# MoBA attention in a hybrid decoder block: the product with V written head-dimension first, the softmax denominator summed beside it

## The chip, the cores and the metric

One Trainium2 chip, all 8 of its cores. Each core runs the same program on its own data: core c handles batch entry c // 2 and one half of that entry's 4096 positions. The cores don't exchange anything. The metric is the device time in microseconds (us) of the slowest core, from a single launch.

The engines named in the profile: PE is TensorE (matrix products, into PSUM banks of 128 partitions x 512 float32), PEld its weight loads, ACT is ScalarE, DVE is VectorE, POOL is GpSimd, SP is SyncE. POOL and SP also issue the DMA transfers.

## What is computed

The whole block is an RMS norm, one input projection, two parallel branches (an HGRN2 recurrence and a block-sparse attention called MoBA), gated sum, output projection and a SwiGLU FFN. The change touches the attention branch alone. Per head, cut to what matters:

```python
# q, k: RMS-normalised per head; 8 heads of 128; blocks of 256 keys
gate = einsum('bhqd,bhnd->bhqn', q, mean(k over each block))
_, sel = top_k(where(n < current block, gate, -inf), 3)
logits = q . k * Dh**-0.5 + relative bias      # own block (causal) and the 3 selected past blocks
p = softmax(logits, axis=-1)
out = einsum('bhqs,bhsd->bhqd', p, v)
```

The kernel doesn't gather the selected blocks. It forms the scores of a query with every key up to its own block and adds -30000 to those of blocks that aren't selected, so that their exponentials are zero.

## The kernel before

The program is written as one list of operations, each with an engine and the names it reads and writes. `Sched.emit` (L37) keeps the order of the list within each engine: an engine's instructions run in exactly the order in which the code adds them, and each waits by semaphores for the operations of other engines on which it depends. On all engines but PE an operation also waits for earlier operations of its own engine on which it depends. A barrier stands between stages, and nothing is started before it.

The stages on each core are: norm and transpose of 4096 positions (to 85 us), the attention (85 to 1251 us), the HGRN2 recurrence, the gated branch products, the output projection with the second norm, and the FFN. Each core computes K and V for 4096 positions (the 2048 of its own half and 2048 ahead of them) and outputs for its own 2048 queries.

The attention runs head by head, 8 times:

1. Loads: three weight slices of this head (Wk3, Wq3, Wv3, 256 KB each) and a bias table (Bt), as four DMA issues on POOL (L222 is the helper's line for every DMA). All four tiles exist twice, by head parity `p`, so that POOL can issue the loads for a head while the one before it is computed.
2. Projections: 12 jobs of 8 matmuls (L229), each with a square on ACT (L394), a product with a matrix of ones on PE (L396) that sums over partitions, Ln and Exp on ACT (L398, L400: the power -1/2), and a scaling on DVE (L402).
3. Gates and V: L441 to L486, with V projected at L428 and copied into `Vaug` at L432. `Vaug` holds 32 key tiles of 128 keys x 130, and column 128 is set to one.
4. Four query groups of 512 queries. Group g has `nkt` key tiles of 128 keys: 20, 24, 28 and 32, together 104 a head and 832 over the 8 heads. For each key tile j:
   - `qk_op` (L542) writes the transposed scores, keys on partitions and 512 queries along, into PSUM bank j % 2: one matmul with K as the stationary side and a second one that adds the mask. The last four tiles of each group are on the diagonal: they start at column 0, 128, 256 and 384 (`lo`) and have three to six narrower matmuls.
   - `exp_op` (L549) takes the exponential on ACT from that bank into `PT`, bf16, three buffers in turn.
   - `pv_op` (L558) multiplies with V. It is added one tile late, so that PE's order is QK(j+1), PV(j), QK(j+2), PV(j+1).

   Here `pv_op` makes four matmuls. Each takes 128 columns of `PT` (128 queries) as the stationary side and the 129 columns of `Vaug` as the moving side. So bank 2 + i collects, for 128 queries on the partitions, 128 output dimensions and in column 128 the sum of the exponentials, the denominator.

   At the end of a group, for i in 0 to 3: a reciprocal of column 128 on DVE (L580), a copy scaled by it on ACT (L584), and a transpose on PE (L589) into bank 6. A last copy on ACT (L594) puts the 128 x 512 result, head dimension on partitions, into `attT`.

The next group's or the next head's operations stand behind these in every engine's order.

Of the kernel before, what the change touches and what calls it, by code (L numbers as in the profile page):

```python
# [7 lines left out]
F32 = mybir.dt.float32  # L8
BF16 = mybir.dt.bfloat16
AF = mybir.ActivationFunctionType  # L10
ALU = mybir.AluOpType
# [167 lines left out]
def build_program(stop_after=None, taps=(), heads=None):  # L179
    nc = bass.Bass("TRN2", target_bir_lowering=False)  # L180
    s = Sched()
# [29 lines left out]
    out = dout("out", [NOWN, D])  # L211
# [7 lines left out]
    PS = [stack.enter_context(nc.psum_tensor(f"ps{i}", [128, 512], F32)) for i in range(8)]  # L219
# [19 lines left out]
    ident = sb("ident", [128, 128], BF16)  # L239
    ones_bf = sb("ones_bf", [128, 128], BF16)  # L240
# [5 lines left out]
    attT = sb("attT", [128, H, NOWN], BF16)  # L246
# [107 lines left out]
    selt = ar.alloc([128, 4, 16], F32)  # L354
    PT = [ar.alloc([128, 512], BF16) for _ in range(3)]
    rden = ar.alloc([128, 4], F32)
    att_tm = [ar.alloc([128, 128], BF16) for _ in range(2)]

    s.add("sp", dma(gq_s, qg.rearrange("o d -> d o")), w=["gq_s"], dma=True)
    s.add("sp", dma(gk_s, kg.rearrange("o d -> d o")), w=["gk_s"], dma=True)  # L360
# [13 lines left out]
    for hi_, h in enumerate(heads):  # L374
# [119 lines left out]
        for g in range(4):  # L494
            c0 = 8 + 2 * g
            nkt = 2 * c0 + 4
            qc0 = g * 512

            def classify(n, r_, i, c0=c0):
                qb_, qi = c0 + i // 2, i % 2  # L500
                if n > qb_:
                    return "SKIP"
                if n == qb_:
                    if r_ == qi:
                        return "DIAG"
                    return "OFF" if r_ < qi else "SKIP"
                if n == qb_ - 1 and r_ == 1 and qi == 0:
                    return "NEAR"
                return "FAR"

            def qk_op(j, g=g, qc0=qc0, p=p):
                n, r_ = j // 2, j % 2
                cls = [classify(n, r_, i) for i in range(4)]
                lo = min(i for i in range(4) if cls[i] != "SKIP")
                assert all(c != "SKIP" for c in cls[lo:])
                bank = j % 2
                st = PS[bank]
                terms = [(lo * 128, 512, KT[:, j * 128:(j + 1) * 128], QT[:, qc0 + lo * 128:qc0 + 512])]
                i = lo
                while i < 4:  # L520
                    if cls[i] == "FAR":
                        k = i
                        while k < 4 and cls[k] == "FAR":
                            k += 1
                        terms.append((i * 128, k * 128, oneh[:, n * 128:(n + 1) * 128],
                                      maskTb[:, qc0 + i * 128:qc0 + k * 128]))
                        i = k
                        continue
                    if cls[i] == "NEAR":
                        terms.append((i * 128, (i + 1) * 128, oneh[:, n * 128:(n + 1) * 128],  # L530
                                      maskT0[:, qc0 + i * 128:qc0 + (i + 1) * 128]))
                        terms.append((i * 128, (i + 1) * 128, ident[:], Bt[p][:, 1, :]))
                    elif cls[i] == "DIAG":
                        terms.append((i * 128, (i + 1) * 128, ident[:], Bt[p][:, 0, :]))
                    elif cls[i] == "OFF":
                        terms.append((i * 128, (i + 1) * 128, ident[:], Bt[p][:, 1, :]))
                    i += 1

                def fn(pe):
                    last = None  # L540
                    for ti_, (a, b_, l, r2) in enumerate(terms):
                        last = pe.matmul(st[:, a:b_], l, r2, start=(ti_ == 0), stop=(ti_ == len(terms) - 1))  # L542
                    return last
                s.add("pe", fn, r=[("KT", j // 4), ("QT", g), ("maskT0", g), ("maskTb", g), ("Bt", p), "oneh", "ident"],
                      w=[("ps", bank)])
                return lo, bank

            def exp_op(j, lo, bank, pt):
                s.add("act", lambda e: e.activation(out=PT[pt][:, lo * 128:512], in_=PS[bank][:, lo * 128:512],  # L549
                                                    func=AF.Exp), r=[("ps", bank)], w=[("PT", pt)])  # L550

            def pv_op(j, lo, pt, c0=c0):
                last_js = [2 * (c0 + i // 2) + (i % 2) for i in range(4)]

                def fn(pe):
                    last = None
                    for i in range(lo, 4):
                        last = pe.matmul(PS[2 + i][:, 0:129], PT[pt][:, i * 128:(i + 1) * 128], Vaug[:, j, 0:129],  # L558
                                         start=(j == 0), stop=(j == last_js[i]))
                    return last  # L560
                s.add("pe", fn, r=[("PT", pt), ("V", j // 4), "Vaug1"], w=[("ps", 2 + i) for i in range(lo, 4)])

            DA = 99
            prev = None
            for j in range(nkt):
                lo, bank = qk_op(j)
                pt = pt_ctr % 3
                pt_ctr += 1
                exp_op(j, lo, bank, pt)
                if prev is not None and DA >= 2:  # L570
                    pv_op(*prev)
                prev = (j, lo, pt)
            if DA < 2:
                break
            pv_op(*prev)
            if DA < 3:
                break
            for i in range(4):
                a = i % 2
                s.add("dve", lambda e, i=i: e.reciprocal(out=rden[:, i:i + 1], in_=PS[2 + i][:, 128:129]),  # L580
                      r=[("ps", 2 + i)], w=[("rden", i)])
                if DA < 4:
                    continue
                s.add("act", lambda e, i=i, a=a: e.activation(out=att_tm[a], in_=PS[2 + i][:, 0:128],  # L584
                                                              func=AF.Copy, scale=rden[:, i:i + 1]),
                      r=[("ps", 2 + i), ("rden", i)], w=[("att_tm", a)])
                if DA < 5:
                    continue
                s.add("pe", lambda pe, i=i, a=a: pe.transpose(out=PS[6][:].bitcast(BF16)[:, 512 + i * 128:512 + (i + 1) * 128],  # L589
                                                              in_=att_tm[a], identity=ident[:]),  # L590
                      r=[("att_tm", a), "ident"], w=[("ps6b", i)])
            if DA < 6:
                break
            s.add("act", lambda e, g=g, h=h: e.activation(out=attT[:, h, g * 512:(g + 1) * 512],  # L594
                                                          in_=PS[6][:].bitcast(BF16)[:, 512:1024], func=AF.Copy),
                  r=[("ps6b", i) for i in range(4)], w=[("attT", h, g)])
            if DA < 7:
                break

    for nm_, t_ in (("KT", KT), ("QT", QT), ("Vaug", Vaug), ("maskT0", maskT0), ("maskTb", maskTb), ("attT", attT[:])):  # L600
        if nm_ in tap_aps:
# [597 lines left out]
```

How the kernel before makes its waits and increments, by code:

```python
            def body(eng):  # L112
                waited = {}
                for i in per_eng[eng_name]:
                    op = ops[i]
                    waits = []
                    for d in sorted(op["deps"]):
                        dop = ops[d]
                        if dop["eng"] == "pe" and eng_name == "pe" and not dop["dma"]:
                            continue
                        waits.append(dop["sig"])
                    if op["dma"] and op["prev"][1] > 0:
                        waits.append(op["prev"])
                    for sem, val in waits:
                        key = id(sem)
                        if waited.get(key, 0) >= val:
                            continue
                        waited[key] = val
                        eng.wait_ge(sem, val)
                    ins = op["fn"](eng)
                    sem, val = op["sig"]
                    ins.then_inc(sem, 16 if op["dma"] else 1)
                for slot in range(self.NDMA):
                    name = f"d_{eng_name}_{slot}"
                    if name in sems:
                        n = (dcnt[eng_name] - slot + self.NDMA - 1) // self.NDMA
                        if n > 0:
                            eng.wait_ge(sems[name], 16 * n)
```

## Time and profile before

| what | value |
|---|---|
| time, median of 2 runs | 3040.64 us (3038.62 to 3042.65) |
| time of the profiled execution | 3039.89 us |
| its span, slowest core (core 2) | 3038.3 us (cores 3021.3 to 3038.3) |
| share of the span busy | PE 77%, ACT 44%, PEld 41%, DVE 33%, POOL 14% |
| granted TensorE clock, mean | 0.917 to 0.921 on the eight cores |
| attention stage on core 2 | from 86 us to 1251 us |

Read the table so: the span is what the trace covers, from the first to the last instruction, and 1.6 us of the measured time lie outside it. The shares are means over stages with different limits, so that 33% for DVE doesn't say how free DVE is inside the attention stage; it does next to nothing there. The granted clock is a share of 2.4 GHz and takes one of two values at any moment, 1.0 or 0.5.

### The profile page before, as it was taken

What the parts mean: (1) busy time and instruction counts of PE and PEld (TensorE: products, weight loads), DVE (VectorE), ACT (ScalarE), POOL (GpSimd) and SP (SyncE); (2) the same over time, 40 slices, a digit from 0 to 9 for tenths busy, and PEclk for the clock granted to TensorE, in tenths of its full rate; (3) what the DMA queues carried; (4) which work ended last, traced back from release to release, by engine and by line L of the source; (5) the groups of instructions that cost most, each with busy time, mean ns of one, the idle gap of its engine ahead of it and who ended that gap; (6) DMA issues with size and microseconds to landing.
All of it is one profiled execution on the core that took longest, in us unless ns stands there. A gap on an engine that the chain in (4) does not pass through costs nothing.

```text
span 3038.3 us, 49603 instructions; the slowest of 8 cores (3021.3 to 3038.3 us)
## 1 busy us (share of the span) xinstructions
PE 2338.8 (77%) x16257; PEld 1246.5 (41%) x16257; DVE 1005.3 (33%) x2092; ACT 1347.9 (44%) x2445; POOL 417.5 (14%) x561
## 2 busy tenths in 40 slices
PE   3688888888888888666666666666677756999999
PEld 2345454444454535333434433433233322444443
DVE  4302020202121121266666666666111123333311
ACT  7476767676666666444444444444111112111100
POOL 4200000000000000122232232223222211111100
PEclk9999999999999999888888888787899988999999
DMA  7301010101010000301101110100322255343743
GB/s 220 44 5 12 2 13 1 13 2 12 2 12 2 1 1 2 29 1 15 15 1 15 15 10 6 15 1 1 28 28 28 28 139 135 36 42 36 89 126 108
DMA packets 165034, 97.90 MB, mean 32 GB/s; under 512 B 140176, under 2 KB 147104, under 8 KB 164784
## 3 DMA queue, kind: packets, MB, share of 16 engines
q0 software_dynamic: 145168, 43.07, 14.3%
q1 hardware_dynamic: 19616, 51.66, 5.6%
q8 instruction: 137, 2.24, 0.3%
q14 instruction: 113, 0.93, 0.1%
HBM read 120.99 MB, written 16.78 MB: 45 GB/s over the span
## 4 chain that ended last, share of the span: by engine, by line
PE 42%; ACT 20%; DVE 14%; issue 12%; DMA 10%; POOL 1%; SPq 1%; ACTq 1%; DVEq 0%; POOLq 0%
PE ps L229 21%; ACT arena L549 7%; PE ps L542 6%; PE ps L558 6%; PE ps L428 4%; DMA hT_pre<-out 4%; DVE arena L872 3%; DMA arena<-x_own 3%; DVE arena L745 2%; ACT arena L398 2%; ACT arena L394 2%; DVE arena L743 1%; DVE arena L760 1%; DMA arena<-w_branch_hg 1%; DVE arena L748 1%
## 5 line engine op out<-in xcount | busy, mean ns | idle before, releaser
L229 PE MATMUL ps<-hT_own,arena 128*128 128x512 bf16 x3200 | 766.0, 395 | 58.2 <-DVE arena L729 46.3
L549 ACT ACTIVATE arena<-ps 128x512 bf16<-128x512 f32 (+1 forms) x832 | 472.9, 573 | 187.0 <-PE ps L542 161.9
L229 PEld LDWEIGHTS ps<-hT_own,arena 128*128 128x128 bf16 x3200 | 313.8, 101 | 449.6 <-issue 126.8
L542 PE MATMUL ps<-arena 128*128 128x512 bf16 (+3 forms) x1664 | 475.1, 365 | 0.0
L558 PE MATMUL ps<-arena 128*128 128x129 bf16 x3136 | 314.7, 220 | 90.2 <-ACT arena L549 85.6
L558 PEld LDWEIGHTS ps<-arena 128*128 128x128 bf16 x3136 | 195.4, 97 | 366.3 <-issue 353.8
L580 DVE RECIPROCAL arena<-ps 128x1 f32<-128x1 f32 x128 | 21.5, 168 | 728.1 <-ACT arena L549 426.1
L1093 ACT ACTIVATE hT_pre<-ps 128x512 f32<-128x512 f32 x88 | 52.5, 597 | 260.8 <-PE ps L229 260.8
L229 PE MATMUL ps<-hT_pre,arena 128*128 128x512 bf16 x512 | 147.3, 443 | 26.4 <-DMA arena<-w_in 26.4
L764 ACT ACTIVATE arena<-arena 128x512 bf16<-128x512 f32 x64 | 40.3, 630 | 232.2 <-DVE arena L760 232.2
L542 PEld LDWEIGHTS ps<-arena 128*128 128x128 bf16 x1664 | 136.3, 99 | 9.9 <-issue 0.5
L229 PE MATMUL ps<-arena 128*128 128x512 bf16 x448 | 112.2, 400 | 21.8 <-DMA arena<-w_out 21.8
L402 DVE SCALAR_TENSOR_TENSOR arena<-ps,arena 128x512 bf16<-128x512 f32 x96 | 72.1, 751 | 170.4 <-ACT arena L400 169.1
L229 PE MATMUL ps<-ohgT,arena 128*128 128x512 bf16 x256 | 73.5, 439 | 69.1 <-DMA arena<-w_branch_hg 69.1
L991 ACT ACTIVATE arena<-ps 128x512 f32<-128x512 f32 x32 | 19.1, 597 | 212.0 <-PE ps L229 212.0
L1095 DVE SCALAR_TENSOR_TENSOR hT_pre<-hT_pre,ps 128x512 f32<-128x512 f32 x88 | 60.5, 688 | 158.5 <-ACT hT_pre L1093 158.5
L881 POOL CAST arena<-arena 128x128 bf16<-128x128 f32 x128 | 47.7, 373 | 436.6 <-DVE arena L872 433.9
L222 POOL DMA_DIRECT2D arena<-w_in x72 | 63.9, 904 | 302.7 <-PE ps L396 172.9
L822 PE MATMUL ps<-ident,arena 128*128 128x128 bf16 x256 | 31.1, 258 | 93.9 <-ACT arena L764 93.9
L995 DVE SCALAR_TENSOR_TENSOR arena<-arena,ps 128x512 f32<-128x512 f32 x32 | 22.0, 688 | 228.2 <-ACT arena L991 228.2
L872 DVE SCALAR_TENSOR_TENSOR arena<-arena,ps 128x128 f32<-128x128 f32 x256 | 88.5, 346 | 27.0 <-PE ps L858 4.3
L229 PEld LDWEIGHTS ps<-hT_pre,arena 128*128 128x128 bf16 x512 | 54.4, 110 | 98.8 <-issue 61.5
(160 smaller groups left out, 3305.5 us busy)
## 6 DMA issues: line engine op xcount, KB each, us to landing
arena<-w_in POOLq DMA_DIRECT2D x72, 256.0 KB, 7.8
arena<-x_own SPq DMA_DIRECT2D x32, 512.0 KB, 4.4
arena<-x_pre SPq DMA_DIRECT2D x16, 512.0 KB, 5.0
out<-arena SPq DMA_DIRECT2D x16, 512.0 KB, 2.9
hT_pre<-out SPq DMA_DIRECT2D x32, 256.0 KB, 3.2
out<-hT_pre SPq DMA_DIRECT2D x32, 256.0 KB, 2.3
arena<-w_ffn_gate POOLq DMA_DIRECT2D x22, 256.0 KB, 4.3
arena<-w_ffn_up POOLq DMA_DIRECT2D x22, 256.0 KB, 5.3
```

Source lines behind the costliest of these rows:

```text
L222: return lambda e: e.dma_start(out=o, in_=i)
L229: last = pe.matmul(out_ap, l, r_, start=(i == 0), stop=(i == n - 1))
L394: s.add("act", lambda e: e.activation(out=sq3[q], in_=pa[:], func=AF.Square), r=[("ps", ba)], w=[("sq3", q)])
L398: s.add("act", lambda e: e.activation(out=rs3[q], in_=pbk[:], func=AF.Ln, scale=1.0 / DH, bias=EPS), r=[("ps", bb)], w=[("rs3", q)])
L402: s.add("dve", lambda e: e.scalar_tensor_tensor(out=dst, in0=pa[:], scalar=gcol, in1=rs3[q], op0=ALU.mult, op1=ALU.mult), r=[("ps", ba), ( ...
L428: last = pe.matmul(PS[bk][:, i * 128:(i + 1) * 128], hT(kt, t0, 128), Wv3[p][:, kt, :], start=(kt == 0), stop=(kt == 7))
L542: last = pe.matmul(st[:, a:b_], l, r2, start=(ti_ == 0), stop=(ti_ == len(terms) - 1))
L549: s.add("act", lambda e: e.activation(out=PT[pt][:, lo * 128:512], in_=PS[bank][:, lo * 128:512], func=AF.Exp), r=[("ps", bank)], w=[("PT" ...
L558: last = pe.matmul(PS[2 + i][:, 0:129], PT[pt][:, i * 128:(i + 1) * 128], Vaug[:, j, 0:129], start=(j == 0), stop=(j == last_js[i]))
L745: sa("D2", "dve", lambda e: e.tensor_tensor_scan(out=bc, data0=resetm, data1=L2, initial=0.0, op0=ALU.mult, op1=ALU.add), r=[("L2", q), "r ...
L872: sa("CH", "dve", lambda e, i=i, sfi=sfi, nsf=nsf: e.scalar_tensor_tensor(out=S_f[nsf], in0=S_f[sfi], scalar=ebl[q][:, i:i + 1], in1=PS[6] ...
L1095: s.add("dve", lambda e, q=q, b0=b0: e.scalar_tensor_tensor(out=sg5[q], in0=th5[q], scalar=1.0, in1=PS[b0][:], op0=ALU.add, op1=ALU.mult), ...
```

## The change

In the loop over key tiles, PV becomes one matmul: V (128 keys x 128) is the stationary side, and all 512 (or the last 384, 256 or 128) columns of `PT` the moving side. The result lies with the head dimension on partitions and 512 queries along in a single bank, 2 for even and 3 for odd groups. The column of ones in `Vaug` is no longer read. Instead DVE adds each `PT` into a float32 sum `PTsum` (the first tile of a group is copied).

At the end of a group POOL rounds `PTsum` to bf16, PE multiplies it with the matrix of ones (which sums over the partitions and leaves the sum in every partition of bank 4), ACT takes Ln and then Exp with scale -1, in place of a reciprocal, and DVE multiplies bank 2 or 3 by that into `attT`. The reciprocals, scaled copies, transposes and the last copy are gone.

```diff
-    att_tm = [ar.alloc([128, 128], BF16) for _ in range(2)]
+    PTsum = [ar.alloc([128, 512], F32) for _ in range(2)]
+    PTs_bf = ar.alloc([128, 512], BF16)
+    rdenf = ar.alloc([128, 512], F32)
...
-            def pv_op(j, lo, pt, c0=c0):
-                last_js = [2 * (c0 + i // 2) + (i % 2) for i in range(4)]
-
-                def fn(pe):
-                    last = None
-                    for i in range(lo, 4):
-                        last = pe.matmul(PS[2 + i][:, 0:129], PT[pt][:, i * 128:(i + 1) * 128], Vaug[:, j, 0:129],
-                                         start=(j == 0), stop=(j == last_js[i]))
-                    return last
-                s.add("pe", fn, r=[("PT", pt), ("V", j // 4), "Vaug1"], w=[("ps", 2 + i) for i in range(lo, 4)])
+            fs = g % 2
+            ob = 2 + fs
+
+            def pv_op(j, lo, pt, nkt=nkt, fs=fs, ob=ob):
+                s.add("pe", lambda pe: pe.matmul(PS[ob][:, lo * 128:512], Vaug[:, j, 0:128], PT[pt][:, lo * 128:512],
+                                                 start=(j == 0), stop=(j == nkt - 1)),
+                      r=[("PT", pt), ("V", j // 4)], w=[("ps", ob)])
+                if j == 0:
+                    s.add("dve", lambda e: e.tensor_copy(out=PTsum[fs], in_=PT[pt]),
+                          r=[("PT", pt)], w=[("PTsum", fs)])
+                else:
+                    s.add("dve", lambda e: e.tensor_tensor(out=PTsum[fs][:, lo * 128:512], in0=PTsum[fs][:, lo * 128:512],
+                                                           in1=PT[pt][:, lo * 128:512], op=ALU.add),
+                          r=[("PT", pt), ("PTsum", fs)], w=[("PTsum", fs)])
...
-            for i in range(4):
-                a = i % 2
-                s.add("dve", lambda e, i=i: e.reciprocal(out=rden[:, i:i + 1], in_=PS[2 + i][:, 128:129]),
-                      r=[("ps", 2 + i)], w=[("rden", i)])
...
+            s.add("pool", lambda e, fs=fs: e.tensor_copy(out=PTs_bf, in_=PTsum[fs]), r=[("PTsum", fs)], w=["PTs_bf"])
+            s.add("pe", lambda pe: pe.matmul(PS[4][:], ones_bf[:], PTs_bf, start=True, stop=True),
+                  r=["PTs_bf", "ones_bf"], w=[("ps", 4)])
+            s.add("act", lambda e: e.activation(out=rdenf, in_=PS[4][:], func=AF.Ln), r=[("ps", 4)], w=["rdenf"])
+            s.add("act", lambda e: e.activation(out=rdenf, in_=rdenf, func=AF.Exp, scale=-1.0), r=["rdenf"], w=["rdenf"])
+            s.add("dve", lambda e, g=g, h=h, ob=ob: e.tensor_tensor(out=attT[:, h, g * 512:(g + 1) * 512], in0=PS[ob][:],
+                                                                    in1=rdenf, op=ALU.mult),
+                  r=[("ps", ob), "rdenf"], w=[("attT", h, g)])
```

PE at the end of the first group of a head, before (L542 is the scores, L558 PV, L589 the transposes; `ps` is PSUM, `arena` every SBUF tile of the stage):

```order
L558 MATMUL ps<-arena 128x129 x3
L542 MATMUL ps<-arena 128x128
L542 MATMUL ps<-arena,ident 128x128
L558 MATMUL ps<-arena 128x129 x3
L589 MATMUL ps<-ident,arena 128x128 x4
L542 MATMUL ps<-arena 128x512 x4
L558 MATMUL ps<-arena 128x129 x4
```

And after the change, where the scores are L544, PV is L558 and the product with ones L580:

```order
L558 MATMUL ps<-arena 128x384
L544 MATMUL ps<-arena 128x128
L544 MATMUL ps<-arena,ident 128x128
L558 MATMUL ps<-arena 128x256
L558 MATMUL ps<-arena 128x128
L580 MATMUL ps<-arena,ones_bf 128x512
L544 MATMUL ps<-arena 128x512 x4
```

The product with ones stands where the four transposes stood, and the next group's first scores still stand behind it.

POOL's own order from the loads of head 0 on, before. Each four rows (or three in one, and a table) are the loads of one head:

```order
L222 DMA arena<-w_in 128x8x128 x3
L222 DMA arena<-btab 128x256
L222 DMA arena<-w_in 128x8x128 x3
L222 DMA arena<-btab 128x256 [waits d_pool_0]
L222 DMA arena<-w_in 128x8x128 [waits d_pool_1,c_pe_0]
L222 DMA arena<-w_in 128x8x128 [waits d_pool_2,c_pe_0]
L222 DMA arena<-w_in 128x8x128 [waits d_pool_3,c_pe_0]
L222 DMA arena<-btab 128x256 [waits d_pool_4,c_pe_0]
```

And after the change, where L579 is the rounding of `PTsum`:

```order
L222 DMA arena<-w_in 128x8x128 x3
L222 DMA arena<-btab 128x256
L579 CAST arena<-arena 128x512 [waits c_dve_0]
L579 CAST arena<-arena 128x512 [waits c_pool_0,c_pe_0,c_dve_0] x3
L222 DMA arena<-w_in 128x8x128 x3
L222 DMA arena<-btab 128x256 [waits d_pool_0]
L579 CAST arena<-arena 128x512 [waits c_pool_0,c_pe_0,c_dve_0] x4
L222 DMA arena<-w_in 128x8x128 [waits d_pool_1]
```

Four casts of each head now stand between its loads and those of the next head, and each cast waits for DVE.

## Rows read from the trace of the kernel before

**Rows 1.** The page, groups: busy us, mean ns, idle us of the engine, what ended most.

```profile
L549 ACT ACTIVATE arena<-ps 128x512 bf16<-128x512 f32 (+1 forms) x832 | 472.9, 573 | 187.0 <-PE ps L542 161.9
```

**Rows 2.** Timeline, two key tiles of a steady stretch: start us, length us, engine, line.

```profile
206.05 1.26 ACT L549 ACTIVATE arena<-ps 128x512 bf16<-128x512 f32 x2 [0.40 <-PE ps L542]
...
206.79 0.39 PE L558 MATMUL ps<-arena 128*128 128x129 bf16 x4 [0.18 <-ACT arena L549]
...
207.01 0.59 PE L542 MATMUL ps<-arena 128*128 128x512 bf16 x2
```

**Rows 3.** Timeline, end of head 0's first group and start of its second.

```profile
168.93 1.16 ACT L549 ACTIVATE arena<-ps 128x512 bf16<-128x512 f32 x2 [0.35 <-PE ps L542]
...
170.38 0.67 ACT L549 ACTIVATE arena<-ps 128x256 bf16<-128x256 f32 x2 [0.29 <-PE ps L542]
...
172.65 1.02 PE L542 MATMUL ps<-arena 128*128 128x512 bf16 x4
172.90 0.60 ACT L594 ACTIVATE attT<-ps 128x512 bf16<-128x512 bf16 x1 [0.46 <-PE ps L589]
173.40 1.08 ACT L549 ACTIVATE arena<-ps 128x512 bf16<-128x512 f32 x2
```

**Rows 4.** Timeline of DVE in the HGRN2 stage: L745 waits for the row ahead.

```profile
1401.96 0.69 DVE L743 TENSOR_TENSOR arena<-arena 128x512 f32<-128x512 f32 x1 [0.86 <-ACT arena L741]
1402.76 1.23 DVE L745 TENSOR_TENSOR_SCAN arena<-arena 128x512 f32<-128x512 f32 x1
```

**Rows 5.** DVE groups by form, whole run: busy us, mean ns.

```profile
L781 DVE TENSOR_TENSOR arena<-arena 128x512 f32<-128x512 f32 x32 | 24.9, 777 | 0.0
L845 DVE TENSOR_TENSOR arena<-arena,ps 128x512 bf16<-128x512 bf16 x32 | 22.0, 688 | 3.7 <-DVE arena L841 0.5
L791 DVE TENSOR_TENSOR arena<-arena 128x256 f32<-128x256 f32 x32 | 13.6, 425 | 0.1
```

**Rows 6.** POOL: one-input operations (ns min/median/max), then groups by form.

```profile
L274 POOL TENSOR_SCALAR arena<-arena x32: 187/376/1069, 10.9 to 81.2; 128x1 f32<-128x1 f32 x32
...
L881 POOL CAST arena<-arena x128: 286/293/624, 1308.7 to 2126.6; 128x128 bf16<-128x128 f32 x128
...
L1001 POOL TENSOR_TENSOR arena<-arena 128x512 bf16<-128x512 f32 x32 | 40.3, 1260 | 235.0 <-DVE arena L998 235.0
```

**Rows 7.** Timeline of projection jobs: product with ones, Ln, Exp, square, product with ones.

```profile
109.77 0.38 PE L396 MATMUL ps<-arena,ones_bf 128*128 128x512 bf16 x1 [0.32 <-ACT arena L394]
...
110.24 0.60 ACT L398 ACTIVATE arena<-ps 128x512 f32<-128x512 f32 x1 [0.62 <-PE ps L396]
110.93 0.63 ACT L400 ACTIVATE arena<-arena 128x512 f32<-128x512 f32 x1
111.47 0.58 ACT L394 ACTIVATE arena<-ps 128x512 bf16<-128x512 f32 x1
...
112.19 0.38 PE L396 MATMUL ps<-arena,ones_bf 128*128 128x512 bf16 x1 [0.16 <-ACT arena L394]
```

**Rows 8.** Timeline, first loads of the HGRN2 stage and the first matmuls behind them.

```profile
1255.72 7.04 POOL L222 DMA_DIRECT2D arena<-w_in  x8
...
1262.87 3.51 PE L229 MATMUL ps<-hT_pre,arena 128*128 128x512 bf16 x8 [9.02 <-DMA arena<-w_in]
```

**Rows 9.** The loads from w_in in the attention stage: issue to landing.

```profile
DMA to landing us min/median/max: 4.3/5.2/16.8
```

**Rows 10.** Timeline: a load of head 2 during head 0, and the start of head 1.

```profile
122.62 0.89 POOL L222 DMA_DIRECT2D arena<-w_in  x1 [20.56 <-PE ps L396]
...
246.90 3.61 PE L229 MATMUL ps<-hT_pre,arena 128*128 128x512 bf16 x16
```

**Rows 11.** Stretches: two groups of 24 tiles, then 3.6 us at 1262.8 us; the value ahead of the last two is PEclk.

```profile
746.40:765.20 18.80, 16.38 (x143) 8.54 (x141) 0.34 (x2) 13.69 (x26) 0.00 (x0) 1.00 0.00 1
603.20:623.30 20.10, 17.87 (x143) 9.45 (x141) 0.34 (x2) 13.66 (x26) 0.00 (x0) 0.92 0.00 1
...
1262.80:1266.40 3.60, 3.53 (x12) 1.35 (x13) 0.00 (x0) 0.00 (x0) 0.17 (x1) 0.53 1.43 126
```

More of the change, by code:

```diff
@@ L550, in exp_op @@
                                                     func=AF.Exp), r=[("ps", bank)], w=[("PT", pt)])
-            def pv_op(j, lo, pt, c0=c0):
-                last_js = [2 * (c0 + i // 2) + (i % 2) for i in range(4)]
-                def fn(pe):
-                    last = None
-                    for i in range(lo, 4):
-                        last = pe.matmul(PS[2 + i][:, 0:129], PT[pt][:, i * 128:(i + 1) * 128], Vaug[:, j, 0:129],
-                                         start=(j == 0), stop=(j == last_js[i]))
-                    return last
-                s.add("pe", fn, r=[("PT", pt), ("V", j // 4), "Vaug1"], w=[("ps", 2 + i) for i in range(lo, 4)])
-            DA = 99
+            fs = g % 2
[11 more added lines that the diff above has]
+                          r=[("PT", pt), ("PTsum", fs)], w=[("PTsum", fs)])
             prev = None
@@ L569, in build_program @@
                 exp_op(j, lo, bank, pt)
-                if prev is not None and DA >= 2:
+                if prev is not None:
                     pv_op(*prev)
                 prev = (j, lo, pt)
-            if DA < 2:
-                break
             pv_op(*prev)
-            if DA < 3:
-                break
-            for i in range(4):
-                a = i % 2
-                s.add("dve", lambda e, i=i: e.reciprocal(out=rden[:, i:i + 1], in_=PS[2 + i][:, 128:129]),
-                      r=[("ps", 2 + i)], w=[("rden", i)])
[L582 to L598, printed above, removed]
+            s.add("pool", lambda e, fs=fs: e.tensor_copy(out=PTs_bf, in_=PTsum[fs]), r=[("PTsum", fs)], w=["PTs_bf"])
```

## The prediction

> **What bounds the kernel now.** I began with the page [rows 1]: in the attention loop ACT is busy 473 us and waits 162 us for the scores (L542); PE in turn waits for ACT ahead of PV [rows 2]. Each waits for the other, so the loop is a cycle and no engine is full. The timeline of a steady stretch shows its length [rows 2]. The rows repeat to the hundredth: a pair of exponentials takes 1.26 and ACT is idle 0.40 ahead of each, so two key tiles take 1.66 us, 0.83 us a tile. The cycle is: exponential 0.60; 0.14 until PV starts; 0.22 until the next scores start (206.79 to 207.01); scores 0.59; 0.11 until the next exponential. Sum 1.66. PE streams for about 1.3 of that and ACT is busy 1.26. DVE does nothing there. Outside the loop two seams matter: the end of a group, 24 times inside a head [rows 3], and the end of a head, 7 times followed by another head [rows 10].
>
> **The loop.** PV keeps its place in the cycle. Four matmuls of 129 columns take (0.39 - 0.22) / 3 x 4 = 0.23 us of issue; one of 512 columns takes (3.61 - 0.38) / 15 = 0.215 [rows 2, 10]. That is 0.01 us a pair; 832 tiles less 128 diagonal ones are 352 pairs: **-4 us**. The weight loads fall from 3136 to 832, but they run under the matmuls, and the first one, which might count, stays: a fixed stationary side doesn't start earlier in L396 either (112.05 to 112.19, 0.14 from ACT's end to PE as with PV) [rows 7], because the wait stands ahead of the load. Were that gone too, it would be some 0.03 x 352 = 10 us more.
>
> The new work is on DVE: 800 additions that each wait for the one before. Rows with two 512-wide inputs take 0.69 us, whether both are float32 in SBUF or one is bf16 [rows 4, 5], and a row that waits for the one ahead starts 0.80 after it (1401.96 to 1402.76). So 0.80 a tile against 0.83 of the loop: it just keeps up, and with three `PT` buffers it may be late by most of a microsecond before ACT feels it. I take **0**. If an addition costs what L781 does (0.78, and 0.10 for the wait: 0.88), DVE becomes the bound and 704 tiles pay 0.05: +35 us. Below zero nothing can come of it.
>
> **The end of a group**, counted from T, the end of the last exponential: 170.38 + 0.67 = 171.05 [rows 3]. Before, the next group's scores start at T+1.60 (172.65) and its first exponential at T+2.35 (173.40).
> Afterwards, step by step:
> - DVE finishes the sum. The exponential of the fourth tile from the end is over at 168.93 + 0.60 = 169.53; its addition starts at 169.63. The four take 0.69, 0.56, 0.43, 0.30 (512 and 256 columns from rows 4 and 5, 384 and 128 an estimate on the line through them) and 0.10 of wait between: the end is at 171.91, T+0.86.
> - POOL rounds 128 x 512. POOL's cast of 128 columns takes 0.293, its one-column operation 0.19, so 0.8 ns a column, 0.60 for 512; above stands the two-input row with 1.26 [rows 6]. I take 0.60, since it has one input, plus 0.12 on each side for the hand-over (as ACT to PE, rows 2): PE may start at T+1.70, with 1.26 at T+2.36.
> - PE's product with ones to Ln 0.47, Ln to Exp 0.69, Exp to the next ACT row 0.54 [rows 7]. The next group's exponential stands behind both on ACT: T+3.40.
>
> That is 3.40 - 2.35 = 1.05 later, 24 times: **+25 us** (with 1.26 on POOL: +41). The next scores are ready well ahead of that and are no longer what it waits for. The multiplication on DVE follows beside the loop and delays the first additions by about 0.3 us, in a moment when the loop is refilling.
> The Trainium skill, "GPSIMD Engine Reference", section on engine selection, says that GpSimd runs elementwise work with one input at about line rate and with two about twice as slow. By the first this term is the 25 us, by the second the 41; the cast's rows side with the first.
>
> **The end of a head.** Here the diff hides its largest part. Before, POOL has nothing but DMA issues in this stage, and the loads for head 2 go out during head 0 (122.62) [rows 10]. The order shows four casts between the loads of one head and of the next. POOL works in order, and a cast waits for the sum of its group, so the loads for head h+1 can only be issued when head h is over, although their buffers have long been free. The double buffer is lost.
> Before, the first projection starts where the next scores do within a head, at T+1.60 (at 246.90 for head 1). Afterwards the last cast ends at about T+1.58, the loads are issued, and PE waits for Wk3. From first issue to first matmul it takes 1262.87 - 1255.72 = 7.15 with eight loads queued [rows 8]; most loads of this stage went out alone, the median landed after 5.2 and the fastest after 4.3 [rows 9]. With four queued I take the middle of 5.35 (median and hand-over) and 7.15, 6.3: T+7.88, which is 6.3 late. The later slices are needed 19 us and more after the first and are hidden.
> PE stands still meanwhile, and what it does after such a pause is in the rows: at 1262.87 eight matmuls take 3.51 us with the granted clock mostly at 0.5 (1.2 GHz) [rows 8, 11], against 8 x 0.215 + 0.16 = 1.89 at 2.4 GHz: +1.6. The next job may be touched too.
> 7 x (6.3 + 1.6) = **+55 us**; bounds 7 x 4.4 = 31 and 7 x (7.2 + 3.2) = 73.
> At the last head the barrier waits for the multiplication instead of L594: Exp starts at T+2.86, is over at T+3.49, and 0.10 + 0.69 behind it is T+4.28, against 173.50 - 171.05 = 2.45: **+2 us**.
>
> **The clock inside a head.** Of the 24 groups that follow another one, six start at the lower clock (PEclk in 5 us windows at each start). The price is the difference of two windows cut to a group of 24 tiles: 20.1 - 18.8 = 1.3 us [rows 11]. Ahead of them PE was partly busy for some 2.4 us; now it is quiet for about 1.5 us twice. More groups will be hit; none to all 18 others, 0 to 23 us. I take six more: **+8 us**, an estimate.
> The Trainium skill, "TensorE: Matmul & The Clock Gate", section on HAM oscillation, lays the fall at single long pauses, such as a wait for a DMA ahead of every tile. By it the heads pay (the 11 us above) and the groups nothing (0 instead of 8). The six falls speak against it for the groups: no pause there is long.
>
> **Sum.** -4 + 25 + 55 + 2 + 8 = +86. On the profiled execution, 3039.9 us, that is 3126; the median of the runs lies 0.7 higher, and I forecast **3127 us**.
>
> **Rivals.**
> - **The loads are no loss** and the time stays within 2% (61 us, about what a measurement of this kernel tells from no change). If they land in 4.3 us, the clock falls neither at heads nor at further groups, and the first weight load of PV is saved: -14 + 25 + 7 x 4.3 + 2 = +43, 3083 us. For it: landings of lone loads [rows 9]. Against it: the one start behind queued loads took 7.15. It decides once a head's start costs under 4.3 us instead of 7.9 with all else as forecast.
> - **DVE becomes the bound** of the loop, from 0.83 us an addition on. At 0.88 it is 35 us more and the end of a group about 0.3 later: 3127 + 35 + 7 = 3169 us. For it: 4% of slack only, and L781. Against it: L743 and L845 at 0.69, of the same width.
> - **POOL's cast costs 1.26**: 31 x 0.66 = 20 more, 3147 us.
> - **Faster than before**, the other side: PE is left with a quarter of the weight loads, and if the 0.14 us between exponential and PV were that load (the stationary side was what ACT had just written), each pair would lose up to 0.14, 49 us, and the scores might start earlier. It outweighs the seams only if these cost under 49, that is, if the loads were also hidden (25 + 2 + 8 = 35): 3040 - 14 = 3026 us at best. Against it: L396, and the order.
>
> **Chances.** Forecast with its bounds 0.66; DVE-bound 0.10; slow cast 0.09; loads cheap 0.12; faster 0.03. The range must leave out no more than 0.2: low end 3127 less 12 (loads), 8 (groups' clock) and 10 (weight load) gives 3097; high end 3127 plus 18 (heads), 15 (clock) and a part of the slow cast or of DVE, 12, gives 3172. Slower by over 2%, above 3101: 0.85. Within 2%: 0.14. Faster by more: 0.01.
>
> **What the new profile would show.** Right: PE idle for some 6 us at each head's start, ended by the DMA of w_in, 7 times; loads of w_in issued in bursts of three behind a CAST on POOL; a steady pair of exponentials still every 1.65 us; DVE additions 0.69 long; 3.4 us between the last and the next exponential at a group's end. Wrong: pairs further apart than 1.66 with ACT's idle time ended by DVE; loads issued during the head before; a CAST over 1 us. The forecast fails if additions with a bf16 input beside float32 run at another rate than the rows, or if the clock falls in most groups.

## The result, and the profile after

The changed kernel takes **3147.57 us** (median of 11 runs) against 3040.9 (10 runs of the kernel before beside them): a ratio of **1.0348, 95% interval 1.0315 to 1.038**. That is slower, by some 106 us. Forecast were 3127, range 3097 to 3172. Where a median below is much above its lowest run, it holds runs in which a die was slowed for reasons outside the kernel; the ratios leave these out.

The page after; the groups are its section 5, with busy us, mean ns, and idle us ahead with the releaser:

```profile
span 3139.0 us, 46558 instructions; the slowest of 8 cores (3121.3 to 3139.0 us)
...
L565 DVE TENSOR_TENSOR arena<-arena 128x512 f32<-128x512 f32 (+3 forms) x800 | 528.0, 660 | 147.2 <-ACT arena L551 56.9
L551 ACT ACTIVATE arena<-ps 128x512 bf16<-128x512 f32 (+1 forms) x832 | 472.2, 572 | 212.2 <-PE ps L544 186.7
...
L229 PE MATMUL ps<-hT_pre,arena 128*128 128x512 bf16 x512 | 158.1, 468 | 58.6 <-DMA arena<-w_in 58.6
L579 POOL CAST arena<-arena 128x512 bf16<-128x512 f32 x32 | 19.6, 613 | 1215.6 <-DVE arena L565 1215.6
```

The exponentials (L551) cost what they did [rows 1]; the idle time ahead of them grew by 25 us, and PE's scores still end most of it (186.7 of 212.2 us); DVE's additions end 7.8. DVE has its 528 us of additions, and POOL stands for 1215.6 us waiting for DVE: nearly the whole attention stage, in which before it issued loads. PE waits 58.6 us for w_in.

A steady stretch, from the timeline of core 5 (start, length, engine; to be laid beside [rows 2]):

```profile
206.34 0.38 PE L558 MATMUL ps<-arena 128*128 128x512 bf16 x1 [0.19 <-ACT arena L551]
...
206.37 1.49 DVE L565 TENSOR_TENSOR arena<-arena 128x512 f32<-128x512 f32 x2 [0.16 <-DVE arena L565]
206.56 0.59 PE L544 MATMUL ps<-arena 128*128 128x512 bf16 x2
...
207.25 1.24 ACT L551 ACTIVATE arena<-ps 128x512 bf16<-128x512 f32 x2 [0.40 <-PE ps L544]
...
208.89 1.24 ACT L551 ACTIVATE arena<-ps 128x512 bf16<-128x512 f32 x2 [0.40 <-PE ps L544]
```

207.25 to 208.89 is 1.64 (the median of all pairs is 1.647, against 1.657). Two additions take 1.49 with 0.16 ahead of them, so DVE is all but full and still keeps up. ACT waits for PE as before. The loop's cycle is the old one, 0.01 shorter.

The end of head 0's first group on core 5, which answers to [rows 3]:

```profile
171.92 0.66 ACT L551 ACTIVATE arena<-ps 128x256 bf16<-128x256 f32 x2 [0.29 <-PE ps L544]
...
173.69 0.61 POOL L579 CAST arena<-arena 128x512 bf16<-128x512 f32 x1 [74.10 <-DVE arena L565]
...
174.45 0.38 PE L580 MATMUL ps<-arena,ones_bf 128*128 128x512 bf16 x1 [1.50 <-POOL arena L579]
...
174.66 1.02 PE L544 MATMUL ps<-arena 128*128 128x512 bf16 x4
174.92 0.60 ACT L582 ACTIVATE arena<-ps 128x512 f32<-128x512 f32 x1 [2.34 <-PE ps L580]
175.61 0.63 ACT L583 ACTIVATE arena<-arena 128x512 f32<-128x512 f32 x1
176.15 1.07 ACT L551 ACTIVATE arena<-ps 128x512 bf16<-128x512 f32 x2
...
176.87 0.58 PE L558 MATMUL ps<-arena 128*128 128x512 bf16 x1 [1.18 <-ACT arena L551]
```

T, the end of the last exponential, is 172.58. The cast starts at T+1.11, PE at T+1.87, the next exponential at T+3.57; before it was T+2.35. PE is quiet for 1.50 us, works for 1.2, is quiet for 1.18. And the first PV behind it takes 0.58 where the steady one takes 0.38. The view of stretches says why; the value ahead of the last two is the granted clock. The first two rows are the group that starts at 176.15 (its first 5 us, then all of it), the third is head 2's group of 24 tiles:

```profile
176.15:181.15 5.00, 4.23 (x12) 1.30 (x12) 3.10 (x5) 2.85 (x6) 0.00 (x0) 0.66 0.00 0
176.15:195.96 19.81, 18.29 (x75) 6.03 (x75) 15.45 (x24) 13.57 (x25) 0.00 (x0) 0.91 0.00 0
...
490.46:511.25 20.79, 18.36 (x75) 6.48 (x75) 15.40 (x23) 13.57 (x25) 0.00 (x0) 0.84 0.00 1
```

The group starts at a mean of 0.66, so mostly at 1.2 GHz. Of the 24 groups that follow another one 22 have a mean of 0.77 or less in their first 5 us; before, six had. This group of 24 tiles takes 19.81 us at a mean of 0.91, the one in the third row 20.79 at 0.84: in 13 of the 22 the stretch at the lower clock is twice as long as in the other nine and in the kernel before.

The start of the next head on the same core (answers to [rows 8, 10]): the last load of head 0, the end of head 0, and the first projections of heads 1 and 2:

```profile
99.00 0.60 POOL L222 DMA_DIRECT2D arena<-btab  x1
...
252.41 0.61 POOL L579 CAST arena<-arena 128x512 bf16<-128x512 f32 x1 [28.06 <-DVE arena L565]
252.97 2.65 POOL L222 DMA_DIRECT2D arena<-w_in  x3
...
260.90 5.44 PE L229 MATMUL ps<-hT_pre,arena 128*128 128x512 bf16 x15 [7.36 <-DMA arena<-w_in]
...
418.06 2.29 PE L229 MATMUL ps<-hT_pre,arena 128*128 128x512 bf16 x5 [7.17 <-DMA arena<-w_in]
```

POOL issues no load between 99.60 and the cast of head 0's last group, then the three loads of weights in a burst, and PE starts 7.93 us after the first of them. Over the seven heads the first projection starts 9.57, 9.39, 6.21, 7.33, 6.37, 6.35 and 6.20 us after T, against 1.67 each time before. The loads' own view, for the whole stage:

```profile
PE ps L229: 58.6, 9
...
DMA to landing us min/median/max: 4.4/6.6/10.6
```

Where the 101 us between the two profiled executions went, counted from exponential to exponential (core 2 before, core 5 after):

| stretch | before | after | difference |
|---|---|---|---|
| 32 groups, first to last exponential | 659.7 | 684.5 | +24.8 |
| 24 pauses between groups of a head | 56.8 | 85.2 | +28.4 |
| 7 pauses between heads | 376.7 | 428.6 | +51.9 |
| ahead of the first exponential | 155.4 | 157.3 | +1.9 |
| after the last one | 1789.7 | 1783.4 | -6.3 |

### The profile page after: what moved, and what is told of

The parts are those of the page before. It is cut to its first block, busy times and chain, and to the rows that moved or that the text cites. A ratio compares the mean times of both kernels' runs of the same rounds, so it can differ in the third digit from the quotient of the medians.

```text
span 3139.0 us, 46558 instructions; the slowest of 8 cores (3121.3 to 3139.0 us)
## 1 busy us (share of the span) xinstructions
PE 2387.2 (76%) x13857; PEld 1165.0 (37%) x13857; DVE 1545.2 (49%) x2828; ACT 1330.5 (42%) x2349; POOL 437.0 (14%) x593
## 4 chain that ended last, share of the span: by engine, by line
PE 45%; DVE 19%; ACT 16%; issue 11%; DMA 7%; POOL 1%; DVEq 1%; ACTq 0%; SPq 0%; POOLq 0%
PE ps L229 26%; PE ps L544 7%; DVE arena L565 6%; PE ps L558 4%; ACT arena L551 4%; PE ps L430 4%; DVE arena L860 3%; DMA arena<-x_own 2%; DVE arena L733 2%; ACT arena L400 2%; ACT arena L396 2%; DMA arena<-w_in 2%; DVE arena L731 1%; DVE arena L748 1%; DMA arena<-w_branch_hg 1%
## 5 line engine op out<-in xcount | busy, mean ns | idle before, releaser
L229 PE MATMUL ps<-hT_own,arena 128*128 128x512 bf16 x3200 | 767.0, 395 | 52.5 <-DVE arena L717 44.1
L565 DVE TENSOR_TENSOR arena<-arena 128x512 f32<-128x512 f32 (+3 forms) x800 | 528.0, 660 | 147.2 <-ACT arena L551 56.9
L551 ACT ACTIVATE arena<-ps 128x512 bf16<-128x512 f32 (+1 forms) x832 | 472.2, 572 | 212.2 <-PE ps L544 186.7
L544 PE MATMUL ps<-arena 128*128 128x512 bf16 (+3 forms) x1664 | 504.0, 384 | 0.0
L558 PE MATMUL ps<-arena 128*128 128x512 bf16 (+1 forms) x832 | 320.9, 386 | 95.2 <-ACT arena L551 86.7
L558 PEld LDWEIGHTS ps<-arena 128*128 128x128 bf16 x832 | 81.3, 98 | 382.1 <-issue 374.9
L544 PEld LDWEIGHTS ps<-arena 128*128 128x128 bf16 x1664 | 167.2, 101 | 117.7 <-issue 37.6
L229 PE MATMUL ps<-hT_pre,arena 128*128 128x512 bf16 x512 | 158.1, 468 | 58.6 <-DMA arena<-w_in 58.6
L579 POOL CAST arena<-arena 128x512 bf16<-128x512 f32 x32 | 19.6, 613 | 1215.6 <-DVE arena L565 1215.6
L1081 ACT ACTIVATE hT_pre<-ps 128x512 f32<-128x512 f32 x88 | 52.5, 597 | 258.2 <-PE ps L229 258.2
```

Source lines behind the costliest of these rows:

```text
L229: last = pe.matmul(out_ap, l, r_, start=(i == 0), stop=(i == n - 1))
L558: s.add("pe", lambda pe: pe.matmul(PS[ob][:, lo * 128:512], Vaug[:, j, 0:128], PT[pt][:, lo * 128:512], start=(j == 0), stop=(j == nkt - 1 ...
L565: s.add("dve", lambda e: e.tensor_tensor(out=PTsum[fs][:, lo * 128:512], in0=PTsum[fs][:, lo * 128:512], in1=PT[pt][:, lo * 128:512], op=A ...
```

## The experiments

**Loads ahead of the casts.** The loads of head h+1 are issued at the start of head h, so that no cast of head h stands ahead of them (`loads3` holds the four issues of one head).

```diff
-        for (W, c0_, nm) in ((Wk3, C_AK, "Wk3"), (Wq3, C_AQ, "Wq3"), (Wv3, C_AV, "Wv3")):
...
+        if hi_ == 0:
+            loads3(0)
+        if hi_ + 1 < len(heads):
+            loads3(hi_ + 1)
```

> The changed kernel with one edit: the loads for head h+1 are issued on POOL at the start of head h, ahead of head h's four casts, as far as POOL's order allows. Nothing else moves. My theory (the casts hold the loads back; 7 heads pay 7 to 8 us each): the pause between a head's last exponential and the next head's first falls from 61.1 us to about 53.8 and the time by about 52 us, from 3147.6 to about 3095, a ratio to the kernel before of 1.018; the pauses within a head stay at 3.4 to 3.6 us and the clock still falls in about 22 of the 24 groups. Rival (the loads are no loss, the heads start late for another reason, for instance the late multiplication on DVE): head pauses stay near 61 us and the time stays at 3147.

3106.84 us, ratio 1.0228 (1.0204 to 1.0251): 41 us of the 106 are gone. Its timeline at the end of head 0:

```profile
253.27 0.61 POOL L586 CAST arena<-arena 128x512 bf16<-128x512 f32 x1 [28.06 <-DVE arena L572]
...
254.02 0.38 PE L587 MATMUL ps<-arena,ones_bf 128*128 128x512 bf16 x1 [1.48 <-POOL arena L586]
254.24 3.61 PE L229 MATMUL ps<-hT_pre,arena 128*128 128x512 bf16 x16
```

The projections stand right behind the product with ones, at T+2.05 with T at 252.19, and no DMA is in between. The median pause between heads falls from 61.1 to 56.5, the seven together by 37 us. Expected were 53.8 and 3095 us. It doesn't return to the 53.5 of the kernel before: 0.4 is the product with ones, which must be through first, and the projections (34.4 against 32.95) and the gates (19.9 against 18.5) run in part at the lower clock. In the kernel before they do so too, but less.

**Rounding on DVE.** The loads stay where the change has them; the cast goes to DVE.

```diff
-            s.add("pool", lambda e, fs=fs: e.tensor_copy(out=PTs_bf, in_=PTsum[fs]), r=[("PTsum", fs)], w=["PTs_bf"])
+            s.add("dve", lambda e, fs=fs: e.tensor_copy(out=PTs_bf, in_=PTsum[fs]), r=[("PTsum", fs)], w=["PTs_bf"])
```

> The changed kernel with the rounding of the sum to bf16 on DVE instead of POOL; the loads stand in the code where the change left them, but POOL's order holds nothing but loads again. My theory: the head pauses fall as in e1 (52 us in all), and the pause within a head gets shorter by the difference of the casts (0.61 on POOL and a hand-over, against 0.4 to 0.7 on DVE without one), 0.1 to 0.4 us, 24 times: together about 3147 - 52 - 6 = 3088, ratio 1.016. Rival for the heads (another reason than POOL's order): 3140. Rival for the clock (shorter pause, fewer falls): up to 10 us less.

Of its five runs the two lowest took 3087.2 and 3091.02 us, with 3088 expected; there is no ratio. The trace is plain: POOL issues loads of head 2 at 121.81 again, the first projection starts at T+1.9 to T+2.04, and the median pause between heads is 56.4, as with the loads moved. Either edit undoes the wait for the loads, so it was the order of casts and loads on POOL, and not the number of loads or their speed. The pause inside a head is 3.33 instead of 3.54.

**Idle matmuls against the clock.** To the first experiment are added six 512-column matmuls into an unused bank behind the last PV of a group, and six ahead of the first PV of the next. They compute nothing that is used.

```diff
+                    if prev[0] == 0:
+                        filler(6)
                     pv_op(*prev)
...
+            filler(6)
             s.add("pe", lambda pe: pe.matmul(PS[4][:], ones_bf[:], PTs_bf, start=True, stop=True),
```

> e1 with idle matmuls added on PE, whose result nobody reads: six of 512 columns behind the last PV of a group (ahead of the product with ones), and six behind the second scores of a group (ahead of PV of tile 0), 1.3 us each, where PE stood still for about 1.5 us. My theory (the lower clock comes from PE standing still twice at a group's end): the clock falls in hardly any of the 24 groups, group lengths return to those of a clean clock (18.5, 21.8 and 25.1 us for 24, 28 and 32 tiles), and the time falls by another 25 to 30 us against e1, to about 3067, ratio 1.009. Rival (the clock falls because of the new form of PV in the loop itself, one matmul and one weight load where four stood): the fillers change nothing, the falls stay at about 22 and the time at 3095 or somewhat above.

3064.38 us, ratio 1.0082 (1.0062 to 1.0102): 42 us under the first experiment, more than the 25 to 30 expected, by work added. The timeline and the same stretch of head 0's second group:

```profile
173.72 1.46 PE L568 MATMUL ps<-arena,ones_bf 128*128 128x512 bf16 x6
174.62 0.61 POOL L596 CAST arena<-arena 128x512 bf16<-128x512 f32 x1 [72.04 <-DVE arena L580]
175.38 0.38 PE L598 MATMUL ps<-arena,ones_bf 128*128 128x512 bf16 x1 [0.21 <-POOL arena L596]
...
176.45 1.46 PE L568 MATMUL ps<-arena,ones_bf 128*128 128x512 bf16 x6
```

```profile
177.07:195.62 18.55, 16.49 (x79) 5.89 (x77) 15.41 (x23) 13.56 (x25) 0.00 (x0) 1.00 0.00 1
```

The clock is 1.00 through the group, the 24 tiles take 18.55, and no group of the 24 starts low. All 32 groups together take 648.8 us, 28.5 less than in the first experiment; the seven pauses between heads take 7.3 less, since a head's last group has its fillers too, and those inside heads 2.4 less. The pauses inside heads add up to 85.0, as in the changed kernel (85.2), without any fall: next to nothing of their excess over the forecast is the clock's. What the clock does there can be read: in five of the changed kernel's 24, and in 13 of the first experiment's, the time from the product's start to Ln is 0.68 and not 0.47.

**Additions left out.** On top of the first experiment DVE copies the first tile of each group and adds only the last four, so that the denominators lack all others; the end of the group waits for the same chain.

```diff
-                else:
+                elif j >= nkt - 4:
```

> e1 with the additions on DVE left out except those of the last four key tiles of a group, so the denominators are wrong sums and the output isn't the reference's; all else is computed. My theory (DVE at 0.80 us a tile keeps up with a loop of 0.82 and costs nothing there): a steady pair of key tiles still takes 1.647 us and the time is that of e1 within 0.3%, at most 5 us less because DVE reaches a group's last tiles without a backlog. Rival (DVE is the bound or holds PT back): the pair gets shorter, towards 1.3 us, and the time falls by more than 20 us.

3095.69 us, ratio 1.0182 (1.0157 to 1.0206). Its exponentials, by form, in the attention stage:

```profile
L558 ACT ACTIVATE arena<-ps 128x512 bf16<-128x512 f32 x736 | 435.6, 597 | 187.3 <-PE ps L551 168.1 <-ACT arena L558 1.0
```

With all additions that idle time was 191.3 us, 163.6 of it ended by PE and 7.5 by DVE. A pair takes 1.646 either way. DVE isn't the bound of the loop. The time fell by 11 us where at most 5 were expected. In the profiled executions 7 lie in this stage: groups (677.3 to 673.5) and pauses (87.4 to 83.9), with 17 falls instead of 21, and not in the cycle. Why fewer groups fall there wasn't pursued. One thing more shows: without the other additions the sum is ready at T+0.88 in the median against T+0.95, so DVE brings a lag of 0.07 us out of the loop.

**The kernel before, with fillers.** One idle matmul behind the last PV and two ahead of PV(0).

> The kernel before, with idle matmuls on PE whose result nobody reads: one behind the last PV of a group and two ahead of PV of tile 0. My theory (the clock falls because PE is quiet around a group's end, in the old form too): none of the 24 groups starts at the lower clock where six did, and the pause between groups grows by at most 0.2 us: a time within 10 us of the kernel before. Rival (the falls come from elsewhere, such as the projections): about six groups still start at the lower clock.

Two runs, 3042.99 and 3108.43 us; the first is the profiled one. No group starts low (six did), the groups take 652.3 us instead of 659.7, but the heads' pauses take 3.1 more. So the six falls had cost about 7 us, and the seams of the kernel before leave little to win this way. Two runs this far apart tell nothing of the total time.

**The group's end put into the next group.** In the changed kernel each group has a bank and a `PTsum` of its own, so its end needn't stand ahead of the next group's scores. On top of the first experiment the cast with the product, Ln with Exp, and the multiplication are added behind tiles 1, 2 and 4 of the next group, and at a head's end behind the next head's first projection.

```diff
+                if j in (1, 2, 4) and pending_epi:
+                    pending_epi.pop(0)()
...
+            pending_epi.extend([epi_a, epi_b, epi_c])
```

> e1 with the end of a group moved: rounding and product with ones stand behind the second scores of the next group, Ln and Exp behind its third exponential, the multiplication behind its fifth; at a head's end all of it stands behind the next head's first projection. The work is the same. My theory (a group's end costs by the chain DVE, POOL, PE, ACT that the next group's first exponential stands behind, and by the clock that falls while PE waits): the pause between groups falls from 3.4 to 3.7 us to about 1.1 (PV, scores, hand-overs), the clock falls in few groups, groups grow by 0.5 to 1 us for the Ln and Exp now inside them, the head pause by 1.5 us less. Together about 37 us under the kernel before: 3003 us, ratio 0.988. Rival (Ln, Exp and the multiplication inside the loop cost what they cost outside, because ACT and DVE are nearly full there): about 3040 or more, ratio 1.0.

The lowest and profiled one of five runs took 3014.71 us, with 3003 expected; no ratio. The timeline:

```profile
171.42 0.66 ACT L561 ACTIVATE arena<-ps 128x256 bf16<-128x256 f32 x2 [0.29 <-PE ps L554]
...
172.97 1.09 ACT L561 ACTIVATE arena<-ps 128x512 bf16<-128x512 f32 x2 [0.89 <-PE ps L554]
...
175.34 0.59 ACT L596 ACTIVATE arena<-ps 128x512 f32<-128x512 f32 x1
...
176.02 0.63 ACT L597 ACTIVATE arena<-arena 128x512 f32<-128x512 f32 x1
```

Beside the run with fillers the pause is 0.89 instead of 3.54 and the heads' 52.5 instead of 54.95. No group starts low, with the new form of PV and without any filler, so the falls came from the seam and not from PV's form. But 24 tiles take 19.84 instead of 18.55, 1.3 more where 0.5 to 1 was expected: half of what the seam gave comes back inside the group. Two things stand there: PE waits for the cast at the product with ones, and Ln and Exp stand close together on ACT. This run doesn't separate them.

**The last PV carried over too.** On top of that, PV of a group's last tile is added behind the next group's first scores.

```diff
+            if g == 3:
+                prev[0](*prev[1:])
+            else:
+                carry.append(prev)
```

> e5, and the last PV of a group stands behind the first scores of the next group of the same head, as any other PV stands behind the next scores. My theory: the pause between groups falls to 0.1 to 0.3 us, some 0.8 us less than in e5, 24 times: about 2985 us, ratio 0.982. Rival (the scores' bank or the backlog on DVE holds the next group back): the pause stays near 1 us and the time equals e5.

3021.85 us, ratio 0.9941 (0.9925 to 0.9957), against 2985 expected; nothing was won over the run before it. The median pause is 0.37 (0.66 ahead of 24 tiles), but 24 tiles take 20.05: pause and group are 20.71, against 20.73 without this edit, and all groups with the pauses ahead of them 698.5 us against 699.6. The timeline shows what held them:

```profile
172.98 0.61 POOL L596 CAST arena<-arena 128x512 bf16<-128x512 f32 x1 [71.09 <-DVE arena L576]
...
173.74 0.38 PE L597 MATMUL ps<-arena,ones_bf 128*128 128x512 bf16 x1
173.95 0.59 PE L555 MATMUL ps<-arena 128*128 128x512 bf16 x2
...
174.64 0.60 ACT L562 ACTIVATE arena<-ps 128x512 bf16<-128x512 f32 x1 [1.02 <-PE ps L555]
```

The cast ends at 173.59, the product with ones starts 0.15 later, and the scores behind it on PE are late by that, 1.02 us of idle ACT. That exponential, the next group's third, starts 2.77 us after the last one of the group before, with this edit (171.87 to 174.64) and without it (172.08 to 174.85). An in-order queue that waits for the sum holds the next tile's scores, however early the others are ready.

**Five steps, spread.** Cast, product, Ln, Exp and multiplication are each a step, behind tiles 1, 3, 5, 7 and 9. The diff is against the experiment before.

```diff
-                if j in (1, 2, 4) and pending_epi:
+                if j in (1, 3, 5, 7, 9) and pending_epi:
...
-            pending_epi.extend([epi_a, epi_b, epi_c])
+            pending_epi.extend([epi_a, epi_a2, epi_b, epi_b2, epi_c])
```

> e6 with the five steps of a group's end put apart: rounding behind the next group's second tile, product with ones behind its fourth (the cast is long done), Ln behind the sixth, Exp behind the eighth, multiplication behind the tenth. The work is the same. My theory (in e6 a group and its pause still took 20.4 us for 24 tiles against 18.9 of clean loop, because PE stood at the product with ones until the cast was over and because Ln and Exp together are 1.2 us where ACT has 0.4 us free in each pair of tiles; a step alone fits nearly into one pair's gap): a group of 24 tiles with its pause takes about 19.3 us, the time is 20 to 25 us under e6: about 2995 us, ratio to the kernel before 0.986. Rival (ACT's gap isn't free, since it stands on the loop's cycle of exponential, PV and scores): each step costs its full length wherever it stands, the time stays at that of e6, ratio 0.994.

**Ratio 0.983 (0.9808 to 0.9853)**, some 52 us under the kernel before, where 0.986 was expected. The median of seven runs is 3075.72, the lowest 2983.95. It is the fastest version here. From its timeline:

```profile
174.17 0.38 PE L598 MATMUL ps<-arena,ones_bf 128*128 128x512 bf16 x1
...
176.22 0.59 ACT L601 ACTIVATE arena<-ps 128x512 f32<-128x512 f32 x1
...
177.87 0.62 ACT L603 ACTIVATE arena<-arena 128x512 f32<-128x512 f32 x1
...
179.75 0.68 DVE L605 TENSOR_TENSOR attT<-ps,arena 128x512 bf16<-128x512 f32 x1
```

No row of these waits for another engine: each finds its input ready. 24 tiles take 18.78 or 19.06 us, the median pause is 0.66, the heads' 52.8. From the first to the last exponential it is 1040 us against 1093 in the kernel before. The edit moved the product away from the cast and Ln away from Exp at once; how much each gave, these runs don't separate.

## Why the prediction was right, and which term was too small

- **The loop**, -4: -0.010 us a pair as forecast, 352 times -3.5 us. Groups without a fall take 648.8 us in all (the run with fillers); the same for the kernel before, from its shortest groups of each size (15.39, 18.69, 22.00, 25.31, eight times each), is 651.1. So -2.3. The 0.14 between exponential and PV stayed, though V is now the stationary side, so the rival in which it is the load of what ACT had just written is out.
- **DVE keeps up**: right, and that rival is out. The additions take 0.692 us, and a dependent one starts 0.80 after the one ahead. Leaving 672 of them out changed no pair. The additions did end 7.8 us of ACT's idle time, but with the clock's share taken off the groups are 2.3 us shorter than before.
- **The end of a group**, +25: +28.4. The chain is the one forecast: the cast takes 0.613 us (forecast 0.60, so the rival with 1.26 is out), Ln 0.47 behind the product's start, Exp 0.69 behind that, 0.54 to the next exponential. The pause is 3.39 to 3.59 in most groups, 3.54 in the median, against 3.40. The sum is ready at T+0.95 in the median (T+0.80 to T+1.16) and not at T+0.86. The forecast let DVE come out of the loop without a lag, and it brings one of 0.07 (0.88 with most additions left out). Most of the spread is not DVE's: where the exponential of the fourth tile from the end starts at T-2.39 and not at T-2.10, the sum is ready at T+0.80. The two hand-overs took 0.13 and 0.15, not 0.12 each. Times 24, 3 us.
- **The end of a head**, +55: +51.9. The wait for the loads is 5.7 us over the 1.67 of before, mean of seven (4.5 to 7.9; forecast 6.3), so 40 us, and the other 12 lie behind it (forecast 11), projections and gates at the lower clock. The two experiments on POOL's order showed the cause.
- **The clock inside a head**, +8: this step failed, by its size. I took six more falls and wrote that none to all 18 others may come. Sixteen came: 22 of 24. The groups took 684.5 us where 648.8 is their time at the full clock, so 35.7 are the clock's, and by the same count 8.6 before: **+27 us, not +8**. In the experiment that ended the falls the groups gave back 28.5 us. Of the 19 us missed, the count has 13 (ten falls more at 1.3) and the price 6 (35.7 / 22 = 1.6 each, since 13 of the stretches at the lower clock were twice as long as those from which I took the price). My reason spoke for the larger count: two quiet stretches, forecast at about 1.5 us each, took the place of a partly busy one [rows 3], and I still took a third of the range.
- **The last head**, +2: right. The last operation of the attention ends 4.63 us after the last exponential, before it was 2.45. It doesn't show in the table, where the stretch behind the last exponential is 6 us shorter: in the ten profiled executions that stretch, with the same later stages, takes 1783 to 1799 us.

By these terms the forecast, with 27 for 8, would have been 3146, against 3147.57 measured. That it comes so near is in part luck: the profiled execution, from which the terms are read, took 3140.94, since the later stages happened to be short in it. Nor does the rival of a slow cast gain by its 3147: the cast took 0.61, and what lengthened the time was the clock.

The Trainium skill, "TensorE: Matmul & The Clock Gate", has behind the section on HAM oscillation one headed "A second HAM failure mode: psum-queue depth-cycling", in which the clock falls back because of frequent short idle times and not a long wait. The seams of this case are nearer to that section (22 falls, no quiet stretch at the seams over 1.7 us), where the prediction had weighed only the one on long pauses. By the rule on long pauses the groups would have cost 0. But inside the loop PE is idle for 0.19 us in every pair too, and there the clock stayed at 1.00 (the 18.55 us of the run with fillers), so short idle times alone didn't bring it down.

## What to carry to other kernels

Before a compute instruction is put on a queue that also issues loads, look what stands behind it there: one 0.6 us rounding per group, waiting for its sum, cost 40 us of prefetch. When a chain is added at a seam, count the stretches in which PE stands still and price the clock for all seams at once, not for some. And an end of a group that writes only its own buffers belongs inside the next group, one step every second tile, each placed where its input is already there; put in close together, half of what the seam gave was lost again (19.84 against 18.55 for 24 tiles).

## What was not expected of the hardware

- The granted clock fell at 22 of 24 seams although PE was never quiet there for longer than 1.7 us (1.3 to 1.7 and then 0.3 to 1.2 us; before the change the stretches are of 0.4 to 0.7), and stayed up at all 24 when idle matmuls filled the same stretches. Adding matmuls to PE, on which the loop's cycle runs, made the kernel 42 us faster. Which seam falls isn't shown by the stretches alone: the two that didn't fall had the same ones (1.33 and 1.18; 1.53 and 1.18).
- DVE at 97% of the cycle (0.80 of 0.82 us a tile) didn't lengthen a pair; at the seam its lag came to 0.07 us in the median.
- A plain DVE copy from bf16 to float32, 128 x 512, took 0.42 us, against 0.69 for the addition of the same width.
